# An even mixer reordered: norm first, two jobs moved to GpSimd, tiles alternating

### What does this kernel compute?

```python
def even_layer(h, pool_past, h0_re, h0_im, start_pos, pe):
    xn = rmsnorm(h, norm_mix)
    u = xn @ w_in                                   # 1024 x 1024
    u_a, u_b = u[..., :D_POOL], u[..., D_POOL:]     # 512 pooling, 512 state
    ...
    y_a = pool_mix(u_full, start_pos, n_past, w_pool, pool_scale)   # means over 2, 4, 8, 16 tokens
    y_b, hr, hi = s5_mix(u_b, h0_re, h0_im, a_re, a_im, log_dt, b_re, b_im, c_re, c_im, d_skip)
    z = jax.nn.gelu(y_b)
    y_b = z * jax.nn.sigmoid(z @ w_glu + b_glu)
    h = h + jnp.concatenate([y_a, y_b], axis=-1) @ w_out
    h = h + swiglu(rmsnorm(h, norm_ffn), w1, w3, w2)
    return h, u_full[:, -POOL_BUF:], hr, hi
# layer 1: gated linear attention, then a top-2-of-8 expert SwiGLU; one final norm
```

### What does the change do?

The input norm comes ahead of the state parameters on ScalarE and VectorE, and TensorE multiplies zeros ten times while the inputs load. The powers times C and the pooling sums of the prompt move from VectorE to GpSimd (scratch `ptmp`); the samples' pooling sums stay on VectorE. VectorE makes the powers for turning after those times B. State and pooling tiles alternate in the projection (the weights are packed so), state tiles through bank 0 and pooling tiles through bank 1. The step products and the first chunk inputs are issued between the k-steps of projections 5, 6 and 7. Some semaphores are merged.

```diff
 # GpSimd
+            def output_powers():
+                full = [P, STEP, ST, 16]
+                ...
+                for x, (a, b) in enumerate(((cr, ci), (ni, cr))):
+                    g_.tensor_tensor(u0, br, a, ALU.mult)
+                    link(g_.tensor_tensor(u1, bi, b, ALU.mult))
+                    for g in range(2):
+                        r = slice(64 * g, 64 * g + 64)
+                        last = g_.tensor_tensor(cP[r, :, x, :, 16 * g:16 * g + 16].rearrange("p j d c -> p d j c"),
+                                                u0[r], u1[r], ALU.subtract)
+                    ...
+            pool.wait_ge(lam_ready, 1)
+            output_powers()
+            def windows():
+                pool.wait_ge(u_copied, 8)
+                pool.wait_ge(h_ready, 1)
+                ...
+                for g in range(NG):
+                    ...
+                    link(g_.tensor_tensor(new[:, :, s0:], old[:, :, s0:], old[:, :, s0 - w:L - w], ALU.add))
+                    link(g_.tensor_scalar(ycat[:, g, 0:NPROMPT], new[:, 0, 16:], 1.0 / (2 * w), None, ALU.mult))
+                    link(g_.tensor_tensor(ycat[:, g, 0:16], new[:, 0, 16:32], cnt[:, g, :], ALU.mult))
+                    g_.tensor_tensor(ycat[:, g, 0:NPROMPT], ycat[:, g, 0:NPROMPT], upad[:, g, 16:], ALU.subtract
+                                     ).then_inc(d_ready, 1)
+            windows()
 # ScalarE
             for k in range(DC):
                 squares(0, k)
+            act.wait_ge(s5_act, 1)
+            nc.scalar.activation(par[:, 19], par[:, 0], ACT.Sqrt)
+            act.wait_ge(cst_loaded, 2 * 16)
+            std(0)
             act.wait_ge(s5_arg, 1)
             ...
-            nc.scalar.activation(par[:, 19], par[:, 0], ACT.Sqrt)
-            act.wait_ge(cst_loaded, 2 * 16)
-            std(0)
...
-            for o in range(4):
-                stack_steps(o)
-                ...
+            stack_steps(0)
+            act.wait_ge(late_loaded, 4 * 16)
+            copy_pool(0)
+            nc.scalar.activation(cblk[:, 1], cblk[:, 1], ACT.Copy, scale=-1.0)
+            nc.scalar.copy(hP[:, :, :, 0:NSAMP], h0).then_inc(act_ready, 1)
+            stack_steps(1)
+            copy_pool(1)
             copy_input_weights(0)
             copy_input_weights(1)
-            copy_pool(4)
+            stack_steps(2)
+            copy_pool(2)
             copy_input_weights(2)
             copy_input_weights(3)
+            stack_steps(3)
             place_products()
-            copy_pool(5)
-            copy_pool(6)
-            copy_pool(7)
+            copy_pool(3)
 # VectorE
+            v.memset(ycat[:, 0:2, :], 0.0).then_inc(warm_ready, 1)
 ...
+            dve.wait_ge(cst_loaded, 2 * 16)
+            normalize(0)
+            dve.wait_ge(s5_act, 2)
             v.tensor_tensor(lbr, mag, cs, ALU.mult)
 ...
-            block_powers(cP, lamP, ccmp, lamN).then_inc(c_powers, 1)
...
-            windows()
+            sample_windows()
 # TensorE
+            pe.wait_ge(warm_ready, 1)
+            for _ in range(10):
+                mm(pairs[2][:, 0, 0:T], ycat[:, 0, 0:P], ycat[:, 1, :], start=True, stop=True)
             sum_squares(0)
...
                     last = mm(banks[d % 2][:, c0:T], slot(n)[:, (tile + k) % UT, :], rhs[:, k, c0:],
                               start=(k == 0), stop=(k == kc - 1))
+                    if between is not None and k < kc - 1:
+                        between(k)
                 last.then_inc(dense_done, 1)
+                if between is not None:
+                    between(kc - 1)
...
+            def steps_one_and_half(k):
+                if k % 2:
+                    step_product(k // 2 * 3 + 2)
+                else:
+                    step_product(k // 2 * 3)
+                    step_product(k // 2 * 3 + 1)
+
+            def steps_then_inputs(k):
+                if k < 4:
+                    step_product(12 + k)
+                else:
+                    chunk_input(0, 2 * k - 8)
+                    chunk_input(0, 2 * k - 7)
-            for o in range(4):
+            for o in range(5):
                 project_in(o)
             turn_blocks(0)
             turn_blocks(1)
-            project_in(4)
+            project_in(5, steps_one_and_half)
             turn_blocks(2)
             turn_blocks(3)
-            chunk_inputs(0)
-            chunk_inputs(1)
-            step_products()
-            project_in(5)
-            project_in(6)
-            project_in(7)
+            project_in(6, steps_then_inputs)
+            project_in(7, lambda k: chunk_input(1, k))
             chunk_inputs(2)
             outputs(0)
             chunk_inputs(3)
```

More of the change, by code:

```diff
@@ L184, in build @@
         glast = region(2, ST)
+        ptmp = [region(STEP * ST * 16) for _ in range(2)]
         at[0] = 0
@@ L337, in build @@
         u_copied = sem("u_copied")
-        s5_dt, s5_arg, s5_trig = sem("s5_dt"), sem("s5_arg"), sem("s5_trig")
+        s5_act, s5_arg = sem("s5_act"), sem("s5_arg")
         s5b_loaded, zeroed, act_ready = sem("s5b_loaded"), sem("zeroed"), sem("act_ready")
+        lam_ready, warm_ready, pool_link = sem("lam_ready"), sem("warm_ready"), sem("pool_link")
         b_powers, b_turned, w_copied = sem("b_powers"), sem("b_turned"), sem("w_copied")
-        k_done, toep_dve, toep_act, c_powers = sem("k_done"), sem("toep_dve"), sem("toep_act"), sem("c_powers")
+        k_done, toep_ready, c_powers = sem("k_done"), sem("toep_ready"), sem("c_powers")
         v_done, v_used, h_ready, y_done = sem("v_done"), sem("v_used"), sem("h_ready"), sem("y_done")
@@ L374, in build @@
         xt_hi_ready, xt_lo_ready = sem("xt_hi_ready"), sem("xt_lo_ready")
-        fb_tr, fb_gT, fb_gbc, fb_copied, fb_full, fb_up, fb_sil, fb_gpre, fb_gated, fb_down, fb_x = (
-            sem(n) for n in ("fb_tr", "fb_gT", "fb_gbc", "fb_copied", "fb_full", "fb_up", "fb_sil", "fb_gpre",
+        fb_tr, fb_gT, fb_gbc, fb_full, fb_up, fb_sil, fb_gpre, fb_gated, fb_down, fb_x = (
+            sem(n) for n in ("fb_tr", "fb_gT", "fb_gbc", "fb_full", "fb_up", "fb_sil", "fb_gpre",
                              "fb_gated", "fb_down", "fb_x"))
@@ L537, in _, with link @@
             nc.gpsimd.memset(hP[:, :, :, NSAMP:NSAMP + 1], 0.0).then_inc(zeroed, 1)
+            links = [0]
+            def link(ins):
+                links[0] += 1
+                ins.then_inc(pool_link, 1)
+                pool.wait_ge(pool_link, links[0])
+            g_ = nc.gpsimd
+            def output_powers():
+                full = [P, STEP, ST, 16]
+                cr, ci, ni = (bc(x.unsqueeze(3), full) for x in (lamP[:, 0], lamP[:, 1], lamN))
+                br, bi = (bc(ccmp[:, x].unsqueeze(1), full) for x in range(2))
+                u0, u1 = (c.rearrange("p (d j c) -> p d j c", d=STEP, j=ST) for c in ptmp)
+                for x, (a, b) in enumerate(((cr, ci), (ni, cr))):
[5 more added lines that the diff above has]
+                                                u0[r], u1[r], ALU.subtract)
+                    if x == 0:
+                        link(last)
+                last.then_inc(c_powers, 1)
+                pool.wait_ge(c_powers, 1)
@@ new lines, in _ @@
+            pool.wait_ge(zeroed, 1)
+            pool.wait_ge(lam_ready, 1)
+            pool.wait_ge(s5b_loaded, 2 * 16)
+            output_powers()
+            def windows():
+                pool.wait_ge(u_copied, 8)
+                pool.wait_ge(h_ready, 1)
+                cnt = cst[:, C_CNT:C_CNT + 64].rearrange("p (g t) -> p g t", g=NG)
+                L = 16 + NPROMPT
+                cur = upad
+                xnf = xn[:, :, :].rearrange("p a b -> p (a b)")
+                bufs = [xnf[:, 0:4 * L].rearrange("p (g t) -> p g t", g=4),
+                        xnf[:, 4 * L:7 * L].rearrange("p (g t) -> p g t", g=3)]
+                for g in range(NG):
+                    w = 1 << g
+                    new = bufs[0][:, g:4, :] if g % 2 == 0 else bufs[1][:, g - 1:3, :]
+                    old = cur[:, 1:, :] if g else upad
+                    s0 = 2 * w - 1
+                    link(g_.tensor_tensor(new[:, :, s0:], old[:, :, s0:], old[:, :, s0 - w:L - w], ALU.add))
[3 more added lines that the diff above has]
+                                     ).then_inc(d_ready, 1)
+                    pool.wait_ge(d_ready, g + 1)
+                    cur = new
@@ L617, in _ @@
             act.wait_ge(s5_loaded, 16)
-            nc.scalar.activation(par[:, 0], s5p[:, 2], ACT.Exp).then_inc(s5_dt, 1)
+            nc.scalar.activation(par[:, 0], s5p[:, 2], ACT.Exp).then_inc(s5_act, 1)
             act.wait_ge(x_loaded, 16)
@@ L625, in _ @@
             nc.scalar.activation(par[:, 4], par[:, 2], ACT.Sin)
-            nc.scalar.activation(par[:, 5], par[:, 6], ACT.Sin).then_inc(s5_trig, 1)
-            nc.scalar.activation(par[:, 19], par[:, 0], ACT.Sqrt)
-            act.wait_ge(cst_loaded, 2 * 16)
-            std(0)
```

(91 more changed lines are left out.)

6 lines of the change are left out of this document (1 added, 5 removed).

### Where does the old version spend its time?

How to read it: one execution, slowest core, us unless ns; L and a number is a source line. 1 busy time by engine, 2 the same in 40 slices (tenths; PEclk the granted TensorE clock), 3 DMA queues, 4 the chain that set the end, 5 groups by cost and what they waited for, 6 DMA issues and landing times.

```text
span 899.5 us, 12562 instructions
## 1 busy us (share of the span) xinstructions
PE 848.7 (94%) x5119; PEld 771.8 (86%) x5119; DVE 509.8 (57%) x785; ACT 444.0 (49%) x651; POOL 227.5 (25%) x77
## 2 busy tenths in 40 slices
PE   4989899999999999998999999898999999999996
PEld 3788878999999999897998978787988988889885
DVE  5984824322222111269752554657788969868885
ACT  4722925444443443554522224346675766757663
POOL 4000004775875965865510000000000000000000
PEclk9958699999999999999985689998999999999999
DMA  9402914535534634645266002366967969769801
GB/s 365 109 1 94 20 47 163 218 133 178 205 110 180 226 100 183 241 146 198 98 207 251 1 26 83 135 241 261 347 244 294 354 225 355 244 253 344 318 30 50
DMA packets 39755, 163.62 MB, mean 182 GB/s; under 512 B 12616, under 2 KB 13912, under 8 KB 32144
## 3 DMA queue, kind: packets, MB, share of 16 engines
q1 hardware_dynamic: 31184, 152.19, 46.7%
q0 software_dynamic: 2528, 9.06, 2.9%
q10 hardware_dynamic: 5984, 1.54, 2.8%
HBM read 156.56 MB, written 6.22 MB: 181 GB/s over the span
## 4 chain that ended last, share of the span: by engine, by line
PE 61%; issue 13%; POOL 11%; DVE 8%; ACT 5%; DMA 2%; POOLq 0%; SPq 0%; DVEq 0%; ACTq 0%
POOL w_lo L545 11%; PE pair L2065 6%; PE pair L2066 6%; PE pair L2070 6%; PE pair L1678 6%; PE pair L1646 4%; PE pair L1647 4%; PE pair L1648 4%; PE pair L2111 3%; PE pair L2115 3%; PE pair L2112 3%; PE pair L2130 2%; PE pair L1711 2%; ACT work L642 1%; PE pair L1938 1%
## 5 line engine op out<-in xcount | busy, mean ns | idle before, releaser
L545 POOL TENSOR_TENSOR w_lo<-ring,w_hi 128x2048 fp32r<-128x2048 f32 x45 | 206.9, 4607 | 134.2 <-ACT w_hi L720 134.1
L1010 DVE TENSOR_TENSOR m_lo<-ring,m_hi 128x1792 fp32r<-128x1792 f32 (+1 forms) x120 | 193.8, 1648 | 49.7 <-ACT m_hi L850 48.9
L850 ACT CAST m_hi<-ring 128x1792 fp32r<-128x1792 f32 (+1 forms) x120 | 165.9, 1394 | 83.3 <-PE pair L2070 45.3
L1646 PE MATMUL pair<-x_hi,w_hi 128*128 128x280 f32 x544 | 161.7, 297 | 5.1 <-DVE work L1278 4.4
L1647 PE MATMUL pair<-x_lo,w_hi 128*128 128x280 f32 x544 | 160.0, 294 | 0.0
L1648 PE MATMUL pair<-x_hi,w_lo 128*128 128x280 f32 x544 | 159.9, 294 | 0.0
L720 ACT CAST w_hi<-ring 128x2048 fp32r<-128x2048 f32 x45 | 85.8, 1906 | 69.3 <-PE pair L1648 69.3
L1646 PEld LDWEIGHTS pair<-x_hi,w_hi 128*128 128x128 f32 x544 | 104.1, 191 | 6.7 <-DVE work L1278 4.9
L1647 PEld LDWEIGHTS pair<-x_lo,w_hi 128*128 128x128 f32 x544 | 104.0, 191 | 0.1
L1648 PEld LDWEIGHTS pair<-x_hi,w_lo 128*128 128x128 f32 x544 | 103.7, 191 | 0.0
L2065 PE MATMUL pair<-m_hi,xg_hi 128*128 128x448 f32 x256 | 94.5, 369 | 0.9 <-ACT xg_lo L885 0.9
(11 more groups left out here) (363 smaller groups left out, 1418.4 us busy)
## 6 DMA issues: line engine op xcount, KB each, us to landing
ring<-in_main SPq DMA_DIRECT2D x58, 1024.0 KB, 4.9
ring<-in_up SPq DMA_DIRECT2D x64, 896.0 KB, 6.3
ring<-in_down SPq DMA_DIRECT2D x56, 512.0 KB, 5.6
work<-in_sgla POOLq DMA_DIRECT2D x8, 512.0 KB, 6.1
out_glas<-work POOLq DMA_DIRECT2D x8, 512.0 KB, 3.4
xT<-in_xT SPq DMA_DIRECT2D x1, 1120.0 KB, 5.5
out_yT<-xn ACTq DMA_DIRECT2D x4, 132.0 KB, 1.8
out_yT<-xn SPq DMA_DIRECT2D x4, 132.0 KB, 1.8
```

The lines of the kernel that those rows point to most:

```text
L545: nc.gpsimd.tensor_tensor(w_lo[i % 3][:, :, :], ring[:, i % RAW, :].rearrange("p (t m) -> p t m", m=P), w_hi[i % 3][:, :, :].bitcast(F32), ...
L850: nc.scalar.copy(m_hi[n % NHI][:, 0:size], ringf[:, at_:at_ + size]).then_inc(hi_ready, 1)
L1010: v.tensor_tensor(m_lo[:, at_:at_ + size], ringf[:, at_:at_ + size], m_hi[n % NHI][:, 0:size].bitcast(F32), ALU.subtract).then_inc(lo_read ...
L1646: mm(out, wh, hi, start=start, stop=False)
```

### What were the times without the change?

| | |
|---|---|
| three timed runs | 893.9, 879.23, 891.96 us; median 891.96 |
| span of the profiled execution (the page gives no other time for it) | 899.5 us |
| TensorE busy in the span | 848.7 us, 94% |
| VectorE, ScalarE, GpSimd busy | 509.8 (57%), 444.0 (49%), 227.5 us (25%) |
| chain that ended last | TensorE 61%, issue 13%, GpSimd 11%, VectorE 8%, ScalarE 5%, DMA 2% |
| TensorE's granted clock, 40 to 60 us and 60 to 80 us | 0.72 and 0.60 of full |
| HBM traffic over the span | 181 GB/s |

### What was predicted before the run?

The prediction took TensorE at its slow rate to bound the first 119 us, the even mixer. Savings of 6.1, 6.1, 3.3 and 2.2 us, together 17.7, led to a forecast of 874 us, range 857 to 888.

### Faster or slower?

Run time went up by 0.94%.

The changed kernel takes 900.87 us (median of 20 runs, 888.3 to 910.83), the kernel before 892.18 us (20 runs beside it): ratio 1.0094, 95% interval 1.0056 to 1.0131. It is slower by just under 1%. The forecast was 874 us, 857 to 888.

A forecast was written before the change was run, and what follows sets the result against it.

The forecast's parts named there:

- Moving them to GpSimd gives little, and GpSimd has the room: Even mixer: powers times C and pooling sums lie off the path, so moving them from VectorE gives little; no size given.
- The GELU chain on ScalarE stays: Mixer before the output projection: the GELU chain, ending 7.2 us before that projection began, is left as it was.
- only shifts: Between the GELU chain's end and the output projection: the 7.2 us tail moves in time without changing.
- The sum: TensorE's savings in the even mixer: 6.1 us warm-up, 6.1 step products, 3.3 chunk inputs, 2.2 last three projections; together 17.7.
- The forecast cut 11.6 us: Mixer on TensorE: step products save 6.1 us, the 32 chunk inputs 3.3 us, the last three projections 2.2 us.
- the 3.3 us forecast for them: Mixer on TensorE: the 32 chunk inputs go from 222 to 119 ns each, saving 3.3 us.
- not 6.1: Mixer on TensorE: 64 step products between projection steps go from 215 to about 119 ns each, saving 6.1 us.
- 244 forecast: Start of the mixer: warm-up matmuls and the earlier norm bring the sum of squares from 434 to 244 ns a pass.
- The first tile: First projection tile: warm-up brings it from 434 to 244 ns a pass; with the sum of squares, 6.1 us saved.
- 17.7 forecast: Even mixer before its output projection: all of TensorE's savings together, 17.7 us.
- The strongest way to slower: Last three projections: thin products pull the clock down, 48 passes at 434 instead of 289 ns, 7 us more, 899 us; slower 0.06.

### Why was the prediction wrong?

**The main cause.** The changed kernel is slower (900.87 against 892.18 us, ratio 1.0094) because GpSimd's new work stops VectorE, whose powers times B TensorE waits for. With both jobs put back on VectorE and everything else of the change kept, the kernel took 880.82 us, ratio 0.9888; with the powers times C alone moved to GpSimd in the kernel before, 911.73 us, ratio 1.0235. In the changed kernel the eight instructions of the powers times B took 22.6 us instead of 9.4 (2.9 to 3.4 us for each behind the first, where 1.22 was the rule), and TensorE stood 6.7 us for them.

In the mixer the accounts close. With both jobs back TensorE starts the first outputs of the recurrence at 68.7 us, 9.0 us sooner than in the kernel before (77.8 us, its third trace); the powers times C on GpSimd cost 8.9 of that, so the changed kernel starts them at 77.7 us. From there to the output projection the kernel before takes 32.0 us, the kernel with both jobs back 36.6, the changed kernel 40.1: 3.4 us are the price of the pooling sums, and 4.6 us come with the reorder itself, whose outputs, with both jobs back, ran at a granted clock of 0.50 where those of the kernel before had 0.76. Together the output projection starts 8 us later, and the kernel is 8.7 us slower. With the thin products in blocks again that stretch took 35.1 us, without the warm-up 36.7, so most of the 4.6 us comes from neither; what brings the lower clock no run shows.

**The step that failed: "Moving them to GpSimd gives little, and GpSimd has the room", said of the powers times C and the pooling sums.** This step asked whether the moved work lay on the path and whether GpSimd was free, and not what the work does to the engine that it leaves. Seven of the eight instructions of the powers times B, which read two SBUF operands each, ended about 1.08 us behind the end of a GpSimd instruction: the two engines took turns, 2.9 to 3.4 us to a turn. The Trainium skill, "Trainium Architecture — The Big Picture", section "What this means for kernel authors", says that these two engines share a port pair and that it is an exclusive lock, not a split of the bandwidth. The traces agree: with the powers times C started only behind those times B, a 128x16 instruction of 0.17 us lasted 1.91 us beside a GpSimd instruction of 1.97 us. The Trainium skill, "GPSIMD Engine Reference", section "Key points", names two SBUF inputs, or a two-port mode, as what collides; here a 128x544 multiply with one operand in PSUM kept 0.71 us, while one with both in SBUF went from 0.72 to 2.13 us.

The kernel before showed it already. Timeline of that kernel, first 190 us, all engines:

```profile
5.48 3.51 POOL L534 MEMSET ring<- 128x4096 f32 x1
...
6.75 0.18 DVE L1050 TENSOR_TENSOR work<-work 128x16 f32<-128x16 f32 x1 [6.75 <-ACT work L618]
...
7.05 1.97 DVE L1052 TENSOR_SCALAR work<-work 128x16 f32<-128x16 f32 x1
...
11.46 0.17 DVE L1056 TENSOR_SCALAR work<-work 128x16 f32<-128x16 f32 x1
```

The same kind of instruction (L1052, L1056) takes 1.97 us beside GpSimd's memset, until that ends (8.99 us), and 0.17 us without. A row whose length its size cannot explain was the warning. It also shows that not every pair collides: beside the same memset a tensor_tensor with two SBUF operands (L1050) took 0.18 us.

**The pooling sums cost too, off the path as they were.** With them alone put back on VectorE, the output projection started 4.6 us earlier (113.1 against 117.7 us), 3.4 us of it between the first outputs and the output projection. On GpSimd they held up VectorE's rotations, and so TensorE's outputs and the GELUs: of the 6.5 us of waits within the GELU chain 3.1 stay when they are put back, and the rest goes. "The GELU chain on ScalarE stays", and that its tail "only shifts", failed with it, and for the other 3.1 us too: at least 3 us of waits for TensorE stood in the chain of every kernel with the reorder that was traced, and none in that of the kernel before.

**The sum was read from an odd trace.** The prices of 222 ns for a chunk-input record and 215 ns for a step product came from an execution whose granted clock was 0.72 and 0.60 between 40 and 80 us. In a third trace of the kernel before it was 0.92 and 0.82, the prices 118 and 154 ns, and its output projection started at 109.7 us, not 118.8. The first 32 records of chunk inputs, the step products and the last three projections took 34.2 us together in the odd trace and 27.1 us in the third. The forecast cut 11.6 us from the 34.2, to 22.6; in the changed kernel they took 22.6 us, and some 22 us with both jobs back. The price of the interleaved work was right, the price that it replaces 7 us too high. Within it, the chunk inputs already ran at 118 ns, so the 3.3 us forecast for them were not there to win, and the step products had 154 - 119 = 35 ns a record to give, 2.2 us, not 6.1.

**What was right.** The warm-up brought the sum of squares to 246 ns a record, against 244 forecast; left out of the kernel with both jobs back, it cost 3.5 us at the output projection. The first tile did not follow: the first two projections took 9.47 us, 296 ns a record, in the changed kernel and in the third trace of before. Interleaving the thin products was worth 4.6 us at the first outputs and 3.1 us at the output projection. With both jobs back the output projection starts at 105.4 us where the kernel before has 109.6: 4.2 us, a quarter of the 17.7 forecast, since part of what was won in front was lost on the slow outputs. The strongest way to slower that the prediction named, a lower clock for the last three projections, did not happen: the granted clock was 0.98 from 50 to 76 us in the changed kernel. It fell one stage later, to 0.52 from 77.6 to 104.8 us.

**Open.** With both jobs back the kernel gains some 10 us, the mixer only 4. Behind the start of the output projection the three traces of before took 780.7, 784.3 and 784.7 us, the two of the changed kernel 784.7 and 780.7, the two with both jobs back 780.4 and 776.8 us, on the same instructions; the traces differ there in the granted clock, mostly from 370 to 600 us, from run to run. Two kernels whose output projection starts at 105.3 and 105.5 us (both jobs back, and the same with the products within a chunk placed earlier) had ratios of 0.9888 and 0.9969, so a difference of some us in the whole time need not be the mixer's. No run here shows what ties that part to the mixer, nor why one trace of the kernel before had the longer mixer.

### What carries over to other kernels?

Before work moves from VectorE to GpSimd, list what VectorE runs beside it: in these traces many of its instructions with two SBUF operands, and a small copy, were held for the rest of a GpSimd instruction, whatever their own length. So an estimate of the price is the length of GpSimd's instructions alone, summed over the meetings (here seven of 1.95 to 2.4 us make 15 us, and the powers times B took 13.2 us longer), paid on whatever waits for VectorE. Not all are held: an instruction with one operand in PSUM kept its length, and so did two scans of 128x272 (1.34 us together, with GpSimd beside them or without). Better places for such work, not tried here, are stretches where VectorE is idle or reads PSUM. Look for instructions in the old trace that last longer than their size allows. Read prices from a stretch whose granted clock is the usual one: compare the profiled execution's time with the timed runs (899.5 us of span against a median of 892), and take more than one trace, before building a sum on it.

### What did the hardware show that was not expected?

GpSimd pays as well: its 128x1024 multiply took 2.77 to 2.91 us beside VectorE's of that size and 1.95 to 1.97 us beside instructions of 16 columns. And a kernel's stage can have two lengths: the same mixer took 118.8, 109.5 and 109.7 us in three traces of one program, with the granted clock between 40 and 80 us (0.72 and 0.60 in the first, 0.91 to 0.92 and 0.82 to 0.83 in the others) as the difference that the rows show. And work that TensorE did sooner at the full clock was followed by work at the lower of its two levels (1.2 of 2.4 GHz): with both jobs back the granted clock was 1.00 from 41.6 to 68 us and 0.50 from 68.7 to 93.4 us, where the kernel before had 0.81 and 0.76 in the same two stages.
